# Half of the prompt attention placed behind the first expert gathers, and V gathers 44 entries behind the U gathers instead of 64

### Which function is being tuned?

```python
def layer_prompt(x, mem, lp):
    xn = rmsnorm(x, lp['attn_norm'])
    u, cq, ckv, kr, qx, gates = split_projection(xn, lp['w_in'])
    ...
    mla_o = mla_prompt_attention(q_nope, q_rope, c_kv, k_rope, lp['w_uk'], lp['w_uv'])
    mem_k, mem_v = memory_kv(mem, lp['mem_norm'], lp['w_mem_k'], lp['w_mem_v'])
    mem_o = memory_attention(qx, mem_k, mem_v)
    h = x + merge_branches(pool_y, mla_o, mem_o, gates, lp)
    y = h + peer_ffn(rmsnorm(h, lp['ffn_norm']), lp)

def peer_ffn(h, lp):
    ...
    q = jnp.einsum('nd,dhc->nhc', hf, lp['w_peer_q'])
    s1 = jnp.einsum('nhc,kc->nhk', q[..., :PEER_HALF], lp['peer_k1'])
    s2 = jnp.einsum('nhc,kc->nhk', q[..., PEER_HALF:], lp['peer_k2'])
    v1, i1 = lax.top_k(s1, PEER_TOPK)
    v2, i2 = lax.top_k(s2, PEER_TOPK)
    ...
    sc, sel = lax.top_k(cand, PEER_TOPK)
    ...
        a = jax.nn.gelu(jnp.einsum('cd,ckd->ck', hc, peer_u[ic]), approximate=False)
        return jnp.einsum('ck,ckd->cd', gc * a, peer_v[ic])
```

### What does the change do?

`ATT` is put in another order: the 24 units of tiles 1 and 2 stay ahead of `part(0)`; the 24 of tiles 3 and 4 become steps of the background work (`late_heads`), ahead of `part(1)`, with `part(1)` later in the order than before. Their causal mask is added by a matmul instead of by the vector engine. The V gathers begin after 44 U entries. The gather slots are a table with the entries between which each may serve: 14 slots up to entry 34, 11 from 34 to 120, 14 up to 250, 11 again from 265 to 400 and 17 from there; each entry takes the slot that is expected free first. Buffers of tiles 1 and 2 and of tiles 3, 4 and the sample rows are split, so that the first can be given to slots.

```diff
 EH, NKEY, TOPK = 8, 128, 16
-RING = 14
+ALL = 4096
+SLOT_AT = [(0, 37, 0, ALL, None), (1, 159, 0, ALL, None), (2, 195.5, 0, ALL, None),
+           (3, 144, 0, 34, None), (4, 148, 0, 34, None), (5, 152, 0, 34, None),
+           (6, 163, 4, ALL, 12), (7, 167, 4, ALL, 12), (8, 171, 6, ALL, 14), (9, 175, 6, ALL, 14),
+           (10, 179, 8, ALL, 16), (11, 183, 8, ALL, 16), (12, 20, 10, ALL, 16), (13, 24, 10, ALL, 16),
+           (3, 66.5, 120, 250, "att"), (4, 79, 120, 265, "att"), (5, 83, 120, 265, "att")]
+SLOT_AT += [((3, 4, 5, 14, 15, 16, 17)[i], 115.75 + 4 * i, 400, ALL, 32) for i in range(6)]
+RING = 1 + max(slot[0] for slot in SLOT_AT)
 QUARTERS = 4 * SEQ // P + 1
 QW = 32
...
-ATT = [("mla", q, h, P * (q + 1)) for q in range(4) for h in range(H)]
-ATT += [("mem", q, h, MEM) for q in range(4) for h in range(XH)]
+ATT = [("mla", q, h, P * (q + 1)) for q in range(2) for h in range(H)]
+ATT += [("mem", q, h, MEM) for q in range(2) for h in range(XH)]
+FRONT = len(ATT)
+ATT += [("mla", q, h, P * (q + 1)) for q in range(2, 4) for h in range(H)]
+ATT += [("mem", q, h, MEM) for q in range(2, 4) for h in range(XH)]
+
+
+LEAD = 44
 
 
 def gather_order():
 
-    out = [("u", n, e) for n in range(2) for e in range(QW)]
-    for n in range(2, QUARTERS):
-        for e in range(QW):
-            out += [("u", n, e), ("v", n - 2, e)]
-    return out + [("v", n, e) for n in (QUARTERS - 2, QUARTERS - 1) for e in range(QW)]
+    u, v = ([(kind, n, e) for n in range(QUARTERS) for e in range(QW)] for kind in "uv")
+    out = u[:LEAD]
+    for entry, behind in zip(u[LEAD:], v):
+        out += [entry, behind]
+    return out + v[-LEAD:]
 
 
 ORDER = gather_order()
...
+
+
+def assign_slots():
+
+    ready, last, uses = [0] * len(SLOT_AT), [None] * RING, [0] * RING
+    slot_of, turn_of, before = [], [], []
+    for s, (kind, n, e) in enumerate(ORDER):
+        i = min((k for k in range(len(SLOT_AT)) if SLOT_AT[k][2] <= s < SLOT_AT[k][3]), key=lambda k: (ready[k], k))
+        flag = SLOT_AT[i][0]
+        slot_of.append(i)
+        turn_of.append(uses[flag])
+        before.append(last[flag])
+        ready[i] = s + 8 if kind == "u" else PLACE["v", n, e | 3] + 10
+        last[flag], uses[flag] = s, uses[flag] + 1
+    return slot_of, turn_of, before
+
+
+SLOT, TURN, BEFORE = assign_slots()
+FLAG = [SLOT_AT[i][0] for i in SLOT]
+FIRST_IN = {SLOT.index(i): SLOT_AT[i][4] for i in set(SLOT)}
+
+
+def last_in(kb):
+
+    return max(s for s, i in enumerate(SLOT) if SLOT_AT[i][1] == kb)
+
+
+def wait_freed(engine, u_free, v_free, s):
+
+    kind, n, e = ORDER[s]
+    if kind == "u":
+        engine.wait_ge(u_free, u_count(n, e))
+    else:
+        engine.wait_ge(v_free, v_quads(n, e))
...
@@ -184,6 +172,87 @@
 
 GROUPS = att_groups()
 GROUP_OF = {n: g for g, (_, _, a, b) in enumerate(GROUPS) for n in range(a, b + 1)}
+FRONT_GROUPS = GROUP_OF[FRONT]
+
+
+def late_attention():
+
+    start, tick = {}, 0
+    for g in range(FRONT_GROUPS, len(GROUPS)):
+        for u in range(GROUPS[g][2], GROUPS[g][3] + 1):
+            start[u] = tick
+            tick += 1
+        tick += 2
+    return start, tick + 4
+
+
+START_OF, ATT_TICKS = late_attention()
+UNIT_AT = {tick: u for u, tick in START_OF.items()}
+LAST_OF = {START_OF[GROUPS[g][3]]: g for g in range(FRONT_GROUPS, len(GROUPS))}
+
+
+def background_ticks():
+
+    ticks = [44 + 18 * i // 10 for i in range(ATT_TICKS)]
+    ticks += [116 + 245 * h // 100 for h in range(2 * MERGE)]
+    ticks += [234 + 28 * r // 10 for r in range(12)]
+    ticks += [267 + 2 * t for t in range(3)]
+    ticks += [276 + 3 * t for t in range(3)]
+    ticks += [287 + 57 * j // 10 for j in range(QJ + 2)]
+    return ticks
+
+
+TICKS = background_ticks()
+
+
+def wo_loads(g, q):
+
+    return 2 * g + q // 3 + 1 if q % 3 == 0 else g + 1
+
+
+def pq_loads(g, jj):
+
+    return (3 if jj % 3 < 2 else 2) * g + jj // 3 + 1
...
@@ -244,12 +313,17 @@
         spare = at(19.09375, [8])
         unew = at(19.25, [PG, NS])
 
-        xnT = at(20, [DK, NT])
-        pyT = at(37, [4, NT])
-        moT = at(45.5, [4, NT])
-        xoT = at(54, [4, NT])
-        qxT = at(62.5, [4, NT])
-        qT = at(71, [H, NT])
+        def pair(first, second, n):
+
+            return at(first, [n, 2 * P]), at(second, [n, 2 * P + NS])
+
+        xnT = pair(20, 28, DK)
+        pyT = pair(37, 41, 4)
+        moT = pair(45.5, 53.5, 4)
+        xoT = pair(49.5, 58, 4)
+        qxT = pair(62.5, 66.5, 4)
+        qT = pair(71, 79, H)
+        mask = at(4.75, [P])
         cT = at(88, [2, NT])
         krT = at(92.25, [NT])
         cqkv = at(94.5, [TILES, 672])
...
@@ -311,26 +385,26 @@
         prbT = at(150, [2, 4, P])
         otm = at(154, [2, 512])
 
-        wmg = at(163, [2, 12, 2 * P])
-        wo = at(163, [3, DK, 256])
-        wpq = at(163, [3, DK, 2 * P])
-        mgT = at(105, [DK, 288])
-        sig = at(114, [2, 288])
-        qp = at(116.25, [2, 288])
-        hall_a, hall_b = at(62.5, [2, D]), at(37, [3, D])
-        hall = [hall_a[:, 0], hall_a[:, 1], hall_b[:, 0], hall_b[:, 1], hall_b[:, 2]]
-        hn_a, hn_b = at(70.5, [2, D]), at(57, [D])
-        hn = [hn_a[:, 0], hn_a[:, 1], hn_b, hn_a[:, 0], hn_a[:, 1]]
+        WHERE = (163, 115.75)
+        wmg = [at(kb, [2, 12, 2 * P]) for kb in WHERE]
+        wo = [at(kb, [3, DK, 256]) for kb in WHERE]
+        wpq = [at(kb, [3, DK, 2 * P]) for kb in WHERE]
+        mgT = [at(105, [DK, 256]), at(140, [DK, 288])]
+        sig = at(92, [2, 288])
+        qp = at(203.5, [2, 288])
+        hall_b = at(150, [2, D])
+        hall = [at(62.5, [D]), at(71, [D]), hall_b[:, 0], hall_b[:, 1], at(199.5, [D])]
+        hn = [at(kb, [D]) for kb in (75, 88, 66.5, 75, 88)]
         hnT = xnT
-        sc_a, sc_b = at(78.5, [2, QJ, NKEY]), at(49, [QJ, NKEY])
-        sc_s = at(105, [4, NKEY])
-        scores = [sc_a[:, 0], sc_a[:, 1], sc_b, sc_a[:, 0]]
+        sc = [at(kb, [QJ, NKEY]) for kb in (45.5, 105, 79)]
+        sc_s = at(113, [4, NKEY])
+        scores = [sc[0], sc[1], sc[2], sc[0]]
         keysT = at(94.5, [2, P])
         keys = at(95.5, [2, P])
         fold = ident[:, 1, 0:NS]
-        head_parts = hn_a[:, 0]
-        zw = at(119, [2, QW, NS])
-        ring = [at(127 + 4 * i, [D]) for i in range(9)] + [at(187 + 4 * i, [D]) for i in range(RING - 9)]
+        head_parts = at(75, [D])
+        zw = at(187, [2, QW, NS])
+        ring = [at(slot[1], [D]) for slot in SLOT_AT]
         h_dot = bank[:, 2:4].rearrange("p a b -> p (a b)")
         idU = at(1, [2, QW], U32)
         idF = at(1.25, [QW])
...
@@ -584,14 +660,15 @@
             for jj in range(EH):
                 load_queries(0, jj)
 
-            for m in range(MPAIRS):
+            for m in range(2):
                 load_merge(1, m)
-            for q in range(3):
+            sp.wait_ge(at_xm, len(GROUPS))
+            sp.dma_start(hall_b[:], x_prompt[0, 2 * P:4 * P].rearrange("(t p) d -> p t d", p=P)).then_inc(ld_hall, 16)
+            sp.dma_start(hall[TILES - 1][0:NS], x_sample.rearrange("b t d -> (b t) d")).then_inc(ld_hall, 16)
+            for m in range(2, MPAIRS):
+                load_merge(1, m)
+            for q in range(4):
                 load_wo(1, q)
-            sp.wait_ge(mg_mm, 2 * MERGE)
-            sp.dma_start(hall_b[:, 0:2], x_prompt[0, 2 * P:4 * P].rearrange("(t p) d -> p t d", p=P)).then_inc(ld_hall, 16)
-            sp.dma_start(hall_b[0:NS, 2], x_sample.rearrange("b t d -> (b t) d")).then_inc(ld_hall, 16)
-            load_wo(1, 3)
             for jj in range(EH):
                 load_queries(1, jj)
 
...
@@ -638,18 +715,21 @@
                             land[i], 16)
 
             def gather(s, table, ix):
-                pool.indirect_dma_start(out=ring[s % RING], out_offset=None, in_=table[0],
-                                        in_offset=IndirectOffsetOnAxis(ap=ix, axis=0)).then_inc(land[s % RING], 16)
+                pool.indirect_dma_start(out=ring[SLOT[s]], out_offset=None, in_=table[0],
+                                        in_offset=IndirectOffsetOnAxis(ap=ix, axis=0)).then_inc(land[FLAG[s]], 16)
 
             for s, (kind, n, e) in enumerate(ORDER):
                 if s == 0:
                     pool.wait_ge(stored, 16 * 3)
-                if s >= RING:
-                    was, pn, pe = ORDER[s - RING]
-                    if was == "u":
-                        pool.wait_ge(u_free, u_count(pn, pe))
-                    else:
-                        pool.wait_ge(v_free, v_quads(pn, pe))
+                gate = FIRST_IN.get(s)
+                if gate == "att":
+                    pool.wait_ge(at_pv, len(ATT))
+                    pool.wait_ge(at_tm, len(ATT))
+                    pool.wait_ge(at_xm, len(GROUPS))
+                elif gate is not None:
+                    pool.wait_ge(pq_mm, gate)
+                if BEFORE[s] is not None:
+                    wait_freed(pool, u_free, v_free, BEFORE[s])
                 if kind == "u":
```

(218 more changed lines are left out.)

75 lines of the change are left out of this document (37 added, 38 removed).

### What did one profiled run look like?

One profiled execution on the slowest core, in us unless ns is written; L12 is line 12 of the kernel. 1 busy time (PEld: TensorE's weight loads), 2 busy tenths in 40 slices (PEclk: granted clock), 3 DMA queues, 4 the chain that ended last, 5 costly groups with the idle time before them and its releaser, 6 DMA issues.

```text
span 2215.8 us, 22237 instructions
## 1 busy us (share of the span) xinstructions
PE 1360.5 (61%) x6926; PEld 795.6 (36%) x6926; DVE 1196.3 (54%) x2874; ACT 406.1 (18%) x1229; POOL 1107.6 (50%) x1225
## 2 busy tenths in 40 slices
PE   7997777999987678877477633333333333333344
PEld 5885544778876445544144300000000000000011
DVE  2104324521128986556775766866866766866511
ACT  2213222530012220201122111011011011111000
POOL 0003520000005555556666777777777777777774
PEclk9998989899998889888688865556555656566568
DMA  7213652125439999999999999999999999999997
GB/s 213 77 63 104 167 162 89 46 67 164 146 111 369 363 352 395 396 395 367 393 401 399 404 401 401 405 407 406 406 404 405 406 396 401 409 395 409 396 410 310
DMA packets 269164, 687.35 MB, mean 310 GB/s; under 512 B 36039, under 2 KB 119912, under 8 KB 269039
## 3 DMA queue, kind: packets, MB, share of 16 engines
q0 software_dynamic: 161792, 579.94, 66.9%
q1 hardware_dynamic: 107255, 106.00, 15.0%
HBM read 681.84 MB, written 4.18 MB: 310 GB/s over the span
## 4 chain that ended last, share of the span: by engine, by line
DMA 34%; PE 31%; DVE 11%; POOL 9%; issue 7%; SPq 5%; DVEq 2%; ACT 1%; POOLq 0%; ACTq 0%
PE bank L676 20%; DMA arena<-in_peer_v_dram,arena 14%; DMA arena<-in_peer_u_dram,arena 14%; POOL arena L641 9%; PE bank L1152 7%; DVE arena L1904 6%; DVEq L1813 2%; PE bank L672 2%; SPq L512 1%; SPq L516 1%; SPq L513 1%; DMA arena<-in_x_sample_dram 1%; DMA arena<-in_w_pool_out_dram 1%; DMA arena<-in_w_x_out_dram 1%; DMA arena<-in_w_mla_out_dram 1%
## 5 line engine op out<-in xcount | busy, mean ns | idle before, releaser
L1152 PE MATMUL bank<-arena 128*32 128x512 f32 x2176 | 438.7, 948 | 716.1 <-DMA arena<-in_peer_v_dram,arena 716.0
L1904 DVE CUSTOM_DVE_ANT_0 arena<-arena,bank 128x1024 f32<-128x1024 f32 x544 | 654.0, 1220 | 355.8 <-DMA arena<-in_peer_u_dram,arena 340.8
L641 POOL DMA_INDIRECT arena<-in_peer_u_dram,arena x544 | 520.4, 957 | 580.6 <-DVE arena L1850 362.6
L676 PE MATMUL bank<-arena 128*128 128x256 f32 (+7 forms) x2940 | 710.3, 400 | 63.3 <-DVE arena L1782 23.7
L641 POOL DMA_INDIRECT arena<-in_peer_v_dram,arena x544 | 517.0, 950 | 272.5 <-PE bank L1152 138.6
L676 PEld LDWEIGHTS bank<-arena 128*128 128x128 f32 (+2 forms) x2940 | 546.6, 195 | 237.3 <-issue 81.5
L1152 PEld LDWEIGHTS bank<-arena 128*32 128x32 f32 x2176 | 87.7, 147 | 1033.6 <-issue 1033.2
L1186 ACT ACTIVATE arena<-bank 128x256 f32<-128x256 f32 (+12 forms) x322 | 125.5, 419 | 461.4 <-PE bank L1139 158.8
L672 PE MATMUL bank<-arena 128*128 128x128 f32 (+4 forms) x766 | 120.7, 306 | 58.8 <-DMA arena<-in_cache_k_rope_dram 17.5
L633 POOL DMA_DIRECT2D arena<-in_cache_kv_latent_dram x64 | 34.5, 539 | 227.8 <-issue 227.8
L672 PEld LDWEIGHTS bank<-arena 128*128 128x128 f32 (+4 forms) x766 | 101.5, 159 | 93.6 <-issue 47.8
(11 more groups left out here) (158 smaller groups left out, 832.6 us busy)
## 6 DMA issues: line engine op xcount, KB each, us to landing
arena<-in_w_in_dram SPq DMA_DIRECT2D x30, 1024.0 KB, 7.0
arena<-in_w_peer_q_dram SPq DMA_DIRECT2D x16, 1024.0 KB, 15.7
arena<-in_peer_u_dram,arena POOLq DMA_INDIRECT x544, 6.7
arena<-in_peer_v_dram,arena POOLq DMA_INDIRECT x544, 6.5
arena<-in_cache_kv_latent_dram POOLq DMA_DIRECT2D x64, 128.0 KB, 2.4
arena<-in_cache_kv_latent_dram SPq DMA_DIRECT2D x64, 128.0 KB, 2.2
arena<-in_w_o_dram SPq DMA_DIRECT2D x8, 1024.0 KB, 10.5
arena<-in_cache_mem_k_dram SPq DMA_DIRECT2D x8, 512.0 KB, 4.2
```

The lines of the kernel that those rows point to most:

```text
L641: pool.indirect_dma_start(out=ring[s % RING], out_offset=None, in_=table[0], in_offset=IndirectOffsetOnAxis(ap=ix, axis=0)).then_inc(land[ ...
L676: last = pe.matmul(dst, lhs(k), rhs(k), start=(k == 0), stop=(k == n - 1))
L1152: last = pe.matmul(bank[32 * j:32 * j + 32, c], zw[:, n % 2, QW // 4 * j + m], ring[at_slot[j] % RING][:, c * 512:(c + 1) * 512], start=(f ...
L1904: dve.tensor_tensor_reduce(ring[s % RING], ring[s % RING], h_dot, 1.0, 0.0, ALU.mult, ALU.add, act_a[:, n % 2, k:k + 1]).then_inc(u_free, 1)
```

### How fast was the old version?

| what | value |
|---|---|
| time, median of 3 runs | 2219.11 us (2217.36 to 2221.39) |
| the profiled execution: its time, its span | 2217.5 us, 2215.8 us |
| PE, DVE, ACT, POOL busy | 61%, 54%, 18%, 50% |
| bytes moved by DMA, mean rate | 687.35 MB, 310 GB/s |
| first gathers issued | between 660 and 680 us |
| longest wait of a gather issue behind the first, 660 to 900 us | 13.7 us, for the picks |

### Faster or slower?

The kernel needs nearly the same time, 0.28% more.

The changed kernel takes 2224.14 us (median of 11 runs, 2218.45 to 2230.34), against 2217.89 us before in the same sessions (11 runs): a ratio of 1.0028, 95% interval 1.0018 to 1.0039. It is 0.3% slower. The forecast was 2178 us.

A forecast was written before the change was run, and what follows sets the result against it. The prediction took the kernel as bound by its transfers from about 680 us on, so that it ends at the first gather plus the stream. Sum: 2219 - 45.5 + 5 = 2178 us, range 2160 to 2200.

The forecast's parts named there:

- bound by its transfers from the first gather on: From about 680 us on, transfers set the time, at DMA share 1.02 and 406 GB/s between 1400 and 1600 us.
- moves the first gather 45.5 us forward: Serial part ahead of the gathers: attention units taking 33.3 and 12.2 us are removed, so the first gather comes 45.5 us earlier.
- The tail: End of the kernel: claimed to hardly change, with no time added or removed in the sum.
- 5 us of net loss: Stream of gathers: price of the 24 attention units moved behind the first gather, after what the earlier V gathers pay back.
- The prediction's estimate of the vector engine's work, 20 us: Late attention behind the first gather: maxima and outputs of 24 units cost the vector engine about 20 us.
- the late weight loads: Between entries 34 and 120: weight loads that filled the queues there come later; no separate size given.
- The lead: Early gathers: V gathers after 44 instead of 64 entries give queues work while picks are made, paying part of the cost.
- The other side: First 120 entries and 265 to 400: starved transfers lose over 50 us, ending at 2226 us; slower given 0.07.
- the eleven slots: Gather slots between entries 34 and 120, and 265 to 400: with the vector engine they starve transfers in the slower case.

### Why was the prediction wrong?

**What held.** The prediction said that the kernel is bound by its transfers from the first gather on, and that taking 24 attention units away from the serial part ahead of it moves the first gather 45.5 us forward (33.35 + 12.14 us by its rows). It moved from 667.33 to 621.29 us, 46.0 us. The steady part hardly changed either. The tail, which it took as unchanged, grew by about 4 us.

**The step that failed** is the term "5 us of net loss" for what the stream of gathers pays for the moved work. From the first gather to the end the kernel took 53.7 us longer, which used up the whole gain: 2224.14 us against 2217.89 us, ratio 1.0028. The main cause is that an earlier first gather does not start a full stream. The transfers ran below their full rate in the first 680 us behind it: by the rates of the windows 90 us were lost there, against 35 us before. Three things lie behind it; the sum had the second at 5 us net, and the first and the third at nothing.

1. **Gates on slots.** A gather needs a free buffer, a slot. Eight of the slots lie on buffers that the queries of tiles 1 and 2 still read, six on their weights and two on their rows. Six gathers went at once, then GpSimd waited 23.5 us in three pieces for the queries. In the first 40 us the rate was 211 GB/s, against 367 before. In a kernel without the late attention, six more slots that need no such wait brought the time from 2200.16 to 2188.75 us; that run added slots and did not take the gates away. The prediction read the slot table for its number of slots between entries 34 and 120, and not for the waits in its last column. Moving the first gather ahead of work that still holds most of the buffers moves a few gathers, not the stream.

2. **The late attention in a stretch where the vector engine has no time to spare.** Leaving it out brought 2224.14 to 2200.16 us, and the rate in the stretch where it stands from 316 to 400 GB/s. The prediction's estimate of the vector engine's work, 20 us, was right in size: 12.6, 3.4 and 2.1 us for maxima, scalings and outputs. What it left out are waits: the engine also stood 19.8 us waiting for scores of TensorE, ahead of the products that free the slots of U rows. With the maxima and their scalings taken off it, 35.8 us of work and waits, the kernel took 2211.13 us, 13.0 us less. For most of the other 11 us there is an estimate and no run: the first merge weights and the rows of tiles 3 and 4 cannot be loaded until the attention has left its buffers, so 4.3 MB came from 827 us on, when the queues were full; before, such weights began at 695 us. At the full rate this is 10.6 us. The prediction named the engine's work and the late weight loads, and then offset them by the shorter lead at 5 us net.

3. **The merge of tiles 3 and 4, pressed into fewer entries.** It starts 92 gather entries later, and its half steps come every 2.45 entries, not every 3. From 850 to 1200 us the vector engine waited 102.3 us for merge and output matmuls (15.0 us before, and 24.5 us for a load), and TensorE 43.5 us for merge weights. At the old pace the rate from 861 to 1141 us rose from 377 to 394 GB/s, 11.7 us; but 17.6 us were lost behind it, where the work now ends later, and the kernel took 2230.18 us. So the pace is a cause of the loss in its own stretch, and slowing it alone is no cure; what it costs the kernel no run shows. The prediction did not cost it at all.

**The lead** is the number of U gathers that go ahead of the first V gather. The prediction credited the lead of 44 with filling the queues while picks are made. In the changed kernel the shorter lead is worth something: with 64, and the sum of a finished tile back at its place of before, it took 2236.56 us, 12.4 us more. But the credit is not general. In the kernel before, with 14 slots, the lead of 44 alone took 2240.36 us against 2219.0 us: it gained between 80 and 200 us behind the first gather (397 against 375 GB/s) and lost more later, where one wait of TensorE of 15.4 us is for the sum of a finished tile. Which part of those later losses belongs to that wait was not separated.

**The other side.** The prediction's strongest way to a slower kernel, transfers starved for over 50 us and an end at 2226 us, is nearly what came in number, and got a chance of 0.07. Its mechanism is met in part: the vector engine does starve the transfers in the first 120 entries. That the eleven slots do was not tested, and the gates and the merge were not in it, so the match of the number is partly luck. It would have deserved more than 0.07: the profile of before showed the rate already at 351 GB/s with the vector engine 93% busy from 700 to 800 us, so work added there could hardly be free.

**Rivals.** That the price of the late attention was TensorE's, running at half clock when the attention began, does not carry it. TensorE was busy 4.5 of the 80 us from 660 us on at a mean granted clock of 0.55, a mixture near the lower of its levels of 1.2 and 2.4 GHz; in the next two windows of 20 us it was busy 17.2 and 18.8 us at 0.74 and 0.83. The Trainium skill, "TensorE: Matmul & The Clock Gate", section "What's actually happening", says that the throttled state is the default and that activity releases it; this trace agrees, with 0.55 in the idle stretch and 0.83 once TensorE was busy. But with all of TensorE's late work left in place and the maxima gone, 13.0 of the 24.0 us came back, at a mean clock of 0.77 against 0.75 over the stretch. The other 11.0 us are covered by the late loads only as an estimate, so a small share of TensorE's is not excluded.

**What stays open.** With the late attention left out and six open slots more, the kernel took 2188.75 us, still 16.9 us above the 2171.9 us that the earlier start alone would give. That is the size of what is lost more between 200 and 680 us behind the first gather, 17.6 us. Without the attention the rate there hardly moved, 383 against 380 GB/s, so this loss is not its price. How it divides between the pace of the merge, the late start of the weight loads and the eleven slots is open: no run changed the number of slots there. By the median times the stream lost 46.0 + 6.3 = 52.3 us; the two changes that were run account for 35.4 us of it.

### What carries over to other kernels?

When serial work is moved behind the start of a saturated stream, the gain is the earlier start of a stream at full rate, not of its first transfer: list what every buffer of the ring still waits for. Cost the moved work against the stretch it lands in. Where an engine that frees the buffers has little time to spare, count its added work and also the waits that come with it as the upper bound of the price: here 35.8 us of both cost 13.0 us. Look also at what the moved work pushes in turn: here the weight loads that had filled gaps, and a merge that had to be done in fewer entries.

### What did the runs show of the hardware?

With 17 slots instead of 14 from entry 400 on, the late stretch ran at almost the same rate: 406 GB/s from 1301 to 2154 us, against 404 from 1347 to 2200 us before, at a DMA share of 1.02 in both. The rate of the transfers, not the depth of the ring, is the limit there. In the changed kernel a gather took 10.2 us (U) and 11.4 us (V) from issue to landing by the page, against 6.7 and 6.5 us before; between 1700 and 1900 us it was 14.8 and 15.0 us against 6.5 us for both. So more slots there mostly made the queue longer.

Behind the last transfers the 16 matmuls over the last four V gathers took 3.64 us in the changed kernel, at a granted clock of 0.50, and 1.92 us at 1.00 before; these are the two levels of 1.2 and 2.4 GHz.
